# A two-layer trunk on eight cores: first loads in series and in halves, with filler products on TensorE

**Profiler page.** One profiled execution on the slowest core, in us unless ns is written; L12 is line 12 of the kernel. 1 busy time (PEld: TensorE's weight loads), 2 busy tenths in 40 slices (PEclk: granted clock), 3 DMA queues, 4 the chain that ended last, 5 costly groups with the idle time before them and its releaser, 6 DMA issues.

```text
span 2133.1 us, 35473 instructions; the slowest of 8 cores (2118.4 to 2133.1 us)
## 1 busy us (share of the span) xinstructions
PE 1922.8 (90%) x11354; PEld 918.7 (43%) x11354; DVE 970.4 (45%) x1481; ACT 898.7 (42%) x1456; POOL 363.2 (17%) x324
## 2 busy tenths in 40 slices
PE   1789999789999999977899989989976999999997
PEld 0344555334444444434454444444432344444443
DVE  0345454575344343451334534624526744444446
ACT  0366555443121302452665665655665511111133
POOL 0320000330000000003433423333424300000000
PEclk7699999899999999988999999999988999999999
DMA  9702233424243442400111131131131422222004
GB/s 182 169 16 41 40 64 57 80 40 74 52 73 59 80 79 40 79 3 5 40 29 24 37 65 30 35 63 34 30 72 26 80 40 40 40 40 40 1 1 158
DMA packets 40674, 115.14 MB, mean 54 GB/s; under 512 B 7425, under 2 KB 26114, under 8 KB 36018
## 3 DMA queue, kind: packets, MB, share of 16 engines
q0 software_dynamic: 6080, 75.50, 20.8%
q1 hardware_dynamic: 34418, 37.37, 6.6%
HBM read 161.07 MB, written 8.39 MB: 79 GB/s over the span
## 4 chain that ended last, share of the span: by engine, by line
PE 76%; DVE 5%; issue 5%; DMA 4%; ACT 4%; SPq 2%; another core or an unknown queue 2%; POOL 2%; DVEq 0%; ACTq 0%; POOLq 0%
PE ps L448 21%; PE ps L430 20%; PE ps L688 4%; PE ps L739 4%; PE ps L604 3%; PE ps L754 3%; PE ps L534 3%; PE ps L700 3%; PE ps L716 3%; PE ps L777 3%; PE ps L557 3%; DVE U L1179 2%; PE ps L317 2%; DMA U<-U 2%
## 5 line engine op out<-in xcount | busy, mean ns | idle before, releaser
L430 PE MATMUL ps<-hTs,wsl 128*128 128x512 bf16 x1792 | 393.7, 380 | 9.8 <-DVE U L1200 7.2
L894 ACT ACTIVATE U<-ps 128x512 f32<-128x512 f32 x256 | 152.7, 596 | 482.9 <-PE ps L430 482.0
L448 PE MATMUL ps<-U 128*128 128x512 bf16 x1536 | 344.2, 379 | 0.0
L1212 DVE SCALAR_TENSOR_TENSOR xTs<-ps,modv,xTs 128x512 f32<-128x512 f32 x256 | 192.1, 751 | 234.7 <-PE ps L448 234.7
L1200 DVE SCALAR_TENSOR_TENSOR U<-ps,U 128x512 bf16<-128x512 f32 x256 | 177.0, 691 | 243.5 <-ACT U L894 243.1
L430 PEld LDWEIGHTS ps<-hTs,wsl 128*128 128x128 bf16 x1792 | 175.6, 98 | 224.2 <-issue 16.2
L1074 ACT ACTIVATE U<-ps 128x1024 bf16<-128x1024 f32 x224 | 226.7, 1021 | 58.8 <-PE ps L754 47.6
L448 PEld LDWEIGHTS ps<-U 128*128 128x128 bf16 x1536 | 149.2, 98 | 180.9 <-issue 2.6
L739 PE MATMUL ps<-U 128*128 128x256 bf16 (+1 forms) x1152 | 172.5, 274 | 12.0 <-DVE U L1433 11.5
L688 PE MATMUL ps<-hTs,wsl 128*128 128x512 bf16 x512 | 135.8, 393 | 15.1 <-DVE U L1394 14.9
L1412 DVE SCALAR_TENSOR_TENSOR xTs<-ps,modv,xTs 128x512 f32<-128x512 f32 x128 | 94.4, 749 | 102.7 <-PE ps L777 101.9
(11 more groups left out here) (134 smaller groups left out, 2128.9 us busy)
## 6 DMA issues: line engine op xcount, KB each, us to landing
wsl<-wblk POOLq DMA_DIRECT2D x27, 2048.0 KB, 16.5
U<-wblk POOLq DMA_DIRECT2D x8, 2048.0 KB, 15.9
U<-U SPq DMA_DIRECT2D x256, 64.0 KB, 2.0
xTs<-xT SPq DMA_DIRECT2D x4, 2048.0 KB, 21.6
outT<-xTs SPq DMA_DIRECT2D x32, 256.0 KB, 2.4
U<-U SPq DMA_DIRECT2D x256, 8.0 KB
hTs<-wblk POOLq DMA_DIRECT2D x1, 2048.0 KB, 33.5
U<-pos SPq DMA_DIRECT2D x4, 256.0 KB, 8.7
```

The costliest lines, as they stand in the source:

```text
L430: ins = pe.matmul(B.PS[b], w1[:, k * 1024 + j * 128:k * 1024 + (j + 1) * 128], B.hT[:, k, ts_(tb)], start=(k == 0), stop=(k == 7))
L448: ins = pe.matmul(B.PS[b], w2[:, j * 1024 + dch * 128:j * 1024 + (dch + 1) * 128], B.hid[:, j, ts_(tb)], start=(j == 0), stop=(j == 7))
L894: act.activation(B.msq[j % 2], B.PS[b], AF.Square).then_inc(*T.done("msq", l, g, tb, j))
L1212: dve.scalar_tensor_tensor(B.xT[:, dch, ts_(tb)], B.PS[b], gate[:, dch:dch + 1], B.xT[:, dch, ts_(tb)], ALU.mult, ALU.add).then_inc(*T.don ...
```

**Old kernel.**

| what | value |
|---|---|
| time, median of 3 runs | 2133.78 us (2132.3 to 2309.02) |
| the profiled execution | 2134.17 us, span 2133.1 us on core 0 |
| spans of the 8 cores | 2118.4 to 2133.1 us |
| TensorE (PE) busy over the span | 1922.8 us (90%) |
| PE busy 0 to 60 us, in stretches of 10 us | 0.00, 0.00, 7.08, 0.00, 0.00, 4.67 us |
| PE busy 200 to 260 us | 59.80 us |
| granted PE clock 30 to 60 us; 140 to 260 us | 0.55, 0.50, 0.50; 1.00 |
| query and key products of item 0 (L604), 32 from 95.31 us | 6.91 us |

**Reference program.**

```python
c_act = jax.nn.silu(c)
for i in range(DEPTH):                       # 2; x is (8, 2048, 1024) f32
    mod = c_act @ ada_w[i] + ada_b[i]        # 1024 x 6144
    shift_t, scale_t, gate_t, shift_c, scale_c, gate_c = [m[:, None, :] for m in jnp.split(mod, 6, axis=-1)]
    h = rmsnorm(x, norm_g[i, 0]) * (1.0 + scale_t) + shift_t
    if i == 0:
        y = gla_mixer(...)    # h @ w_in gives q, k, v, r and a low-rank gate; chunked gated linear attention; @ w_o
    else:
        y = diff_mixer(...)   # differential softmax attention, 8 heads
    x = x + gate_t * y
    h = rmsnorm(x, norm_g[i, 1]) * (1.0 + scale_c) + shift_c
    y = jnp.square(jax.nn.relu(h @ mlp_w1[i])) @ mlp_w2[i]
    x = x + gate_c * y
return rmsnorm(x, final_g)
```

**Patch.** The small loads now stand ahead of x0, and GpSimd (POOL) waits for x0 before it issues the first weights. Seven blocks (`SPLIT`) are loaded as two halves of 1 MB with a semaphore for each half, and x1, x2 and x3 are issued behind other halves than before. Half of block (0,2) lies in glaB's slot, so that glaB's second half waits until the product with it is done. TensorE gets 16, 12, 24, 20 and 24 products of 512 columns on constants, written to a bank that nobody reads then, around the norm and the rows of the first two blocks. The first norm goes ahead of block (0,0). In GLA items 0 and 1 the sums of squares of quarters 2 and 3 move from behind the first to behind the last value product, and block (0,2) moves behind the decays; ACT and DVE follow in their orders. ACT takes half of the squares of quarter 1.

```diff
+SPLIT = [BIDX[b] for b in (("ada", 0, 0), ("ada", 0, 1), ("ada", 0, 2), ("glaA", 0), ("glaB", 0), ("glaA", 1), ("glaB", 1))]
+H_COUNT = {i: sum(SLOT[j] == SLOT[i] for j in SPLIT if j <= i) for i in SPLIT}
...
 def ada_weights(B, l, nb_, k, half):
-    if SLOT[BIDX[("ada", l, nb_)]] == 3:
-        return B.hT[:, k, 1024 + half * 512:1536 + half * 512]
+    if (l, nb_) == (0, 2):
+        return B.hT[:, k, 1536:2048] if half else B.wsl[1][:, 4096 + k * 512:4608 + k * 512]
+    if BIDX[("ada", l, nb_)] in SPLIT:
+        return B.wsl[SLOT[BIDX[("ada", l, nb_)]]][:, half * 4096 + k * 512:half * 4096 + k * 512 + 512]
     return B.wsl[SLOT[BIDX[("ada", l, nb_)]]][:, k * 1024 + half * 512:k * 1024 + half * 512 + 512]
 
 
+def pe_warm(pe, T, B, count):
+
+    pe.wait_ge(*T.need("cstb"))
+    pe.wait_ge(*T.need("ones"))
+    for _ in range(count):
+        pe.matmul(B.PS[7], B.onesb[:], B.cstb[:], start=True, stop=True)
+
+
 def pe_ada_rows(pe, T, B, free, l, nb_):
-    pe.wait_ge(B.wsem[SLOT[BIDX[("ada", l, nb_)]]], B.wval(BIDX[("ada", l, nb_)]))
+    blk = BIDX[("ada", l, nb_)]
+    pe.wait_ge(B.wsem[SLOT[blk]], B.wval(blk))
     pe.wait_ge(*T.need("cact"))
     pe.wait_ge(*T.need("ones"))
     for half in range(2):
+        if half and l == 0 and nb_ < 2:
+            pe_warm(pe, T, B, 24)
+        if half and blk in SPLIT:
+            pe.wait_ge(B.hsem[SLOT[blk]], B.hval(blk))
         b = ada_bank(l, nb_, half)
         claim(pe, T, free, b, "modrow", l, nb_, half)
         for k in range(8):
...
-        if n == 0:
...
             if n == 7:
                 for k in range(2 * c, 2 * c + 2):
                     pe_norm_step(pe, T, B, free, 1, 1, k)
-            if c == 0 and n in (0, 1):
+            if c == 3 and n in (0, 1):
                 pe_norm(pe, T, B, free, 0, (n + 2,))
-        if n == 0:
-            pe_ada_columns(pe, T, B, free, 0, 2)
         if then:
             pe_gla_decays(pe, T, B, free, m)
+        if n == 0:
+            pe_ada_rows(pe, T, B, free, 0, 2)
+        if then and m % 4 == 0:
+            pe_gla_weights(pe, T, B, "glaA", m // 4, 1)
         for hh in range(2):
             if then:
                 wA = gla_weights(B, m)[0]
-                pe_gla_group(pe, T, B, free, "gq", "gqd", m, hh, wA, 1024, hh * 128)
-                pe_gla_group(pe, T, B, free, "gk", "gki", m, hh, wA, 1024, 256 + hh * 128)
+                pe_gla_group(pe, T, B, free, "gq", "gqd", m, hh, wA[:, 4096:8192], 512, hh * 128)
+                pe_gla_group(pe, T, B, free, "gk", "gki", m, hh, wA[:, 4096:8192], 512, 256 + hh * 128)
             if now:
                 pe_gla_ss(pe, T, B, free, n, hh)
         if n == -1:
             pe_norm(pe, T, B, free, 0, (1,))
         if then:
             if m % 4 == 0:
-                pe_gla_weights(pe, T, B, "glaB", m // 4)
+                pe_gla_weights(pe, T, B, "glaB", m // 4, 0)
             for jj in range(4):
                 pe_gla_group(pe, T, B, free, "gr", "grg", m, jj, gla_weights(B, m)[1], 512, jj * 128)
+        if n == 0:
+            pe_ada_columns(pe, T, B, free, 0, 2)
...
 def pe_program(pe, T, B):
     free = {}
+    pe_warm(pe, T, B, 16)
+    pe_norm(pe, T, B, free, 0, range(1))
+    pe_warm(pe, T, B, 12)
     pe_ada(pe, T, B, free, 0, 0)
-    pe_norm(pe, T, B, free, 0, range(1))
+    pe_warm(pe, T, B, 20)
     pe_ada(pe, T, B, free, 0, 1)
     pe_gla(pe, T, B, free)
     pe_mlp(pe, T, B, free, 0)
...
     act.activation(B.cact[:], B.sm[:, SM_C:SM_C + 8], AF.Silu).then_inc(*T.done("cact"))
-    act_ada(act, T, B, 0, 0)
     for k in range(0, 8, 2):
         act_square(act, T, B, 0, 0, k)
     act_rstd(act, T, B, 0, 0)
+    act_ada(act, T, B, 0, 0)
     act_ada(act, T, B, 0, 1)
...
+def pool_half(pool, T, B, name, half):
+
+    i = BIDX[name]
+    if half == 0 and W_BEFORE[i] is not None:
+        pool.wait_ge(*T.need(*w_free(W_BEFORE[i])))
+    if name == ("glaA", 1):
+        pool.wait_ge(*T.need("h", 0, 3, 7))
+    if name == ("glaB", 0) and half:
+        pool.wait_ge(*T.need("adaps", 0, 2, 0))
+    src = B.wblk_d[i][:, half * 4096:half * 4096 + 4096]
+    sem = (B.wsem, B.hsem)[half][SLOT[i]]
+    if name == ("ada", 0, 2) and half:
+        pool.dma_start(out=B.hT[:, :, 1536:2048], in_=src.rearrange("p (k c) -> p k c", k=8)).then_inc(sem, 16)
+    elif name == ("ada", 0, 2):
+        pool.dma_start(out=B.wsl[1][:, 4096:8192], in_=src).then_inc(sem, 16)
+    else:
+        pool.dma_start(out=B.wsl[SLOT[i]][:, half * 4096:half * 4096 + 4096], in_=src).then_inc(sem, 16)
+
+
 def pool_weights(pool, T, B, first, last):
     for i in range(first, last):
+        if i in SPLIT:
+            pool_half(pool, T, B, BLOCKS[i], 0)
+            pool_half(pool, T, B, BLOCKS[i], 1)
+            continue
         if W_BEFORE[i] is not None:
             pool.wait_ge(*T.need(*w_free(W_BEFORE[i])))
-        if BLOCKS[i] == ("glaA", 1):
-            pool.wait_ge(*T.need("h", 0, 3, 7))
-        if SLOT[i] == 3:
-            pool.dma_start(out=B.hT[:, :, 1024:2048], in_=B.wblk_d[i].rearrange("p (k c) -> p k c", k=8)).then_inc(
-                B.wsem[3], 16)
-        else:
-            pool.dma_start(out=B.wsl[SLOT[i]], in_=B.wblk_d[i]).then_inc(B.wsem[SLOT[i]], 16)
+        pool.dma_start(out=B.wsl[SLOT[i]], in_=B.wblk_d[i]).then_inc(B.wsem[SLOT[i]], 16)
...
+    pool.wait_ge(B.xsem[0], 16)
+    pool_weights(pool, T, B, 0, 2)
     pool_squares(pool, T, B, 0, range(1))
-    pool_weights(pool, T, B, 3, 5)
-    pool_squares(pool, T, B, 0, range(1, 4))
+    pool_weights(pool, T, B, 2, 3)
+    pool.wait_ge(B.xsem[1], 16)
+    pool_half(pool, T, B, ("glaB", 0), 0)
+    pool_squares(pool, T, B, 0, range(1, 2))
+    pool.wait_ge(B.xsem[2], 16)
+    pool_weights(pool, T, B, 4, 5)
+    pool_squares(pool, T, B, 0, range(2, 3))
+    pool_half(pool, T, B, ("glaB", 0), 1)
+    pool_squares(pool, T, B, 0, range(3, 4))
     pool_weights(pool, T, B, 5, m0 + 2)
     pool_squares(pool, T, B, 1, LEAD[1][0:2])
...
     sp.dma_start(out=B.cstf[:], in_=B.cst_d).then_inc(B.cstsem, 16)
-    sp.dma_start(out=B.xT[:, :, ts_(0)], in_=B.xv[:, :, ts_(0)]).then_inc(B.xsem[0], 16)
     sp.dma_start(out=B.waf, in_=B.wa_d).then_inc(B.wasem, 16)
     sp.dma_start(out=B.wa2f, in_=B.wa2_d).then_inc(B.wa2sem, 16)
-    for tb, name in ((1, ("ada", 0, 1)), (2, ("glaB", 0)), (3, ("ada", 0, 2))):
-        sp.wait_ge(B.wsem[SLOT[BIDX[name]]], B.wval(BIDX[name]))
+    sp.dma_start(out=B.xT[:, :, ts_(0)], in_=B.xv[:, :, ts_(0)]).then_inc(B.xsem[0], 16)
+    for tb, name, half in ((1, ("glaA", 0), 1), (2, ("glaB", 0), 0), (3, ("glaB", 0), 1)):
+        i = BIDX[name]
+        if half:
+            sp.wait_ge(B.hsem[SLOT[i]], B.hval(i))
+        else:
+            sp.wait_ge(B.wsem[SLOT[i]], B.wval(i))
         sp.dma_start(out=B.xT[:, :, ts_(tb)], in_=B.xv[:, :, ts_(tb)]).then_inc(B.xsem[tb], 16)
```

More of the change, by code:

```diff
@@ L253, in users @@
             turn = 1 - turn
+    users(("ssq", 0, 0))
     users(*[("ada", 0, part) for part in range(3)])
-    users(("ssq", 0, 0))
     users(*[("ada", 1, part) for part in range(3)])
@@ L267, in gla_banks @@
             users(("gz", m, 0), ("gz", m, 1))
-        if n == 0:
-            users(("ada", 2, 0), ("ada", 2, 1))
         for c in range(4):
@@ L274, in gla_banks @@
                 users(("ssq", 1, 0), ("ssq", 1, 1))
-            if c == 0 and n in (0, 1):
+            if c == 3 and n in (0, 1):
                 users(("ssq", 0, n + 2))
         if n == 0:
-            users(("ada", 2, 2))
+            users(("ada", 2, 0), ("ada", 2, 1))
         for hh in range(2):
@@ L288, in gla_banks @@
             users(("gr", m, 3))
+        if n == 0:
+            users(("ada", 2, 2))
         if n in GLA_ADA_ROWS:
@@ L355, in sq_event @@
 def sq_event(n, tb, k):
-    return ("psq" if n in LEAD or n == 0 and (k % 2 or tb) else "sq", n, tb, k)
+    return ("psq" if n in LEAD or n == 0 and (k % 2 or tb > 1) else "sq", n, tb, k)
 def sq_buffer(B, n, k):
@@ L466, in gla_weights, with pe_gla_weights @@
     return [B.wsl[SLOT[BIDX[(name, it // 4)]]] for name in ("glaA", "glaB")]
-def pe_gla_weights(pe, T, B, name, g):
+def pe_gla_weights(pe, T, B, name, g, half):
     i = BIDX[(name, g)]
-    pe.wait_ge(B.wsem[SLOT[i]], B.wval(i))
+    if half:
+        pe.wait_ge(B.hsem[SLOT[i]], B.hval(i))
+    else:
+        pe.wait_ge(B.wsem[SLOT[i]], B.wval(i))
 def chunk(c):
@@ L527, in pe_gla_out @@
     wB = gla_weights(B, n)[1]
+    if n % 4 == 0 and dchs[0] == 0:
+        pe_gla_weights(pe, T, B, "glaB", n // 4, 1)
     for dch in dchs:
@@ L556, in pe_gla_v @@
     for k in range(8):
-        ins = pe.matmul(B.PS[b], B.hT[:, k, t0:t0 + 128], wA[:, k * 1024 + 512:k * 1024 + 1024],
+        ins = pe.matmul(B.PS[b], B.hT[:, k, t0:t0 + 128], wA[:, k * 512:k * 512 + 512],
                         start=(k == 0), stop=(k == 7))
@@ L636, in pe_gla @@
             pe_gla_out(pe, T, B, free, n - 1, range(6, 8))
-        if n == 0:
-            pe_ada_rows(pe, T, B, free, 0, 2)
         if n == 7:
@@ L641, in pe_gla @@
```

(48 more changed lines are left out.)

**Predicted.** TensorE was taken to bound the kernel once the GLA stages run, with transfers and the conditioning chain holding it up before. Gains of 22.5 + 2.5 - 2 = 23 us gave 2111 us, range 2103 to 2122 us.

**After the run.** The edit saved 0.79% of the run time.

The changed kernel takes 2115.39 us (median of 4 runs, 2114.64 to 2118.66), the kernel before 2132.4 us beside it. The ratio is 0.9921, with a 95% interval of 0.9902 to 0.9941: 17.0 us less.

The account below looks back on a forecast made before the run.

Parts of the forecast that it names:

- the gain reaches the end nearly one for one: Whole kernel: time gained ahead of the GLA stages, where TensorE waits, should reach the end almost one for one.
- The first value product 22.5 us earlier: Head of the kernel: the first big product starts at 61.5 us instead of 84.03, a gain of 22.5 us.
- The scale: Conditioning chain ahead of the norm steps: the scale is ready near 47.5 us instead of 70.
- the 14 us carried over from before: From the scale to the first big product: 14 us, as in the kernel before.
- 2.5 us from the clock at the value products: First 32 value products: filler keeps the clock up, 6.91 us as for query and key products, not 9.49; 2.5 us gained.
- 2 us of stall of the query and key products from the moved norms: Query and key products: the two normalisations moved to a later place may stall them by 2 us.
- The strongest way to the other side: Early transfers: loads in series don't fill the engines, each takes 20.1 or 21.6 us to land; kernel about 2142 us.

**Why the prediction was right: 2111 us forecast, 2115.4 measured.**

**The main cause.** The gain is the order of the early transfers. Before, the weights were issued beside x; x got one 2 KB packet for every 15 KB packet of the weights, 0.79 of 6.74 MB between 5 and 45 us; TensorE's norm products waited until 53 us. With the weights held back until x0, the first quarter of x, had landed, x0 took 11.4 us. In the changed kernel with just that first step undone the first value product came at 87.5 us instead of 63.8, and the time was 2138.9 us instead of 2115.4. In the kernel before with just that step added it came at 63.0 us instead of 83.4, but the next quarter of x then waited, and the time was 2128.2 us. (Positions are medians over the 8 cores of the profiled execution.) The kernel before with the full order of transfers, in whole blocks and without filler, took 2121.0 us and had 11.2 of the 16.5 us that the change gains up to the scores of item 1, the second of the GLA items (157.5 us before, 141.0 after).

**That the gain reaches the end nearly one for one: right for the GLA stages.** The stretch from the scores of item 1 to the attention took 839.9 us before and 838.0 after (mean of the cores).

**The first value product 22.5 us earlier: the mechanism right, the size 19.6.** Two errors in it partly cancelled. The scale, which the norm steps need, was forecast for 47.5 us, and on the slowest core the first norm step began at 56.4 us. x0 landed at 14.3 and not 11 us, and the last half of block (0,1) at 44.1 instead of 40 us. The 24 filler products ahead of its rows outlasted the transfer, and the rows began at 51.1 us. The prediction left the filler out of this sum, the largest miss in it, 7 us on this core. Taken out, it gave back 2.7 us at the first value product and not 7: the rows began straight behind the transfer (46.2 us on one core), but at half the clock, 3.57 us instead of 1.89. Against that, the way from the scale to the first value product took 9.8 us instead of the 14 us carried over from before: POOL was no longer squaring beside DVE's norm steps, which took 0.74 us each instead of 1.52.

**2.5 us from the clock at the value products: mis-sized.** They took 8.61 us instead of 9.49, so 0.9 us. The clock was at 1.00 from 46 to 54 us, in the filler and the rows, and at 0.50 again from 56 to 66 us, while DVE and ACT worked on the norm: filler ahead of that pause did not carry the clock over it.

**2 us of stall of the query and key products from the moved norms: it did not come, and another loss did.** Those of item 1 waited 1.3 us, for ACT's copy of the row of block (0,2), and not for a norm. But the scores of item 0 waited 5.0 us instead of 1.5, because POOL's eight squares of x2 now met DVE's norm steps of quarter 1, one of which took 6.07 us (9.2 us on another core). With these squares put behind the norm steps the wait was 0.7 us and the kernel took 2109.3 us, 6.1 us less. From the first value product to the scores of item 1 the median core took 77.2 us, 74.1 before and 71.1 with the squares put later. The gain up to the scores of item 1 was thus 16.5 us and not 23.

**A gain that the prediction did not have.** From item 1's scores to the end the median core gained another 5.7 us, most of it behind the start of the attention stage (from there to the end 1131.8 us before, 1126.8 after, mean of the cores), which the change does not touch. It came with the filler. Filler alone, in idle time of the kernel before, left the head as it was; the ratio was 0.9984 (0.9973 to 0.9996), the mean span of the cores 2123.4 us instead of 2127.8 over 8 and 11 runs, and the stretch from the attention stage to the end 1125.0 us. In the changed kernel with the squares put later, taking the filler out brought the scores of item 1 3.5 us earlier and still made the kernel slower, 2113.0 us instead of 2109.3 (mean span of the cores 2106.0 instead of 2102.7). In that late stretch less time was spent at the lower clock of 0.5: 48.8 us instead of 57.2 before, and 48.7 with filler alone. How products at the start bring that about is open, and one kernel without filler (the full order of transfers) had 53.7 us at the lower clock and 1128.3 us there too. The slowest core gained less than the median one (19.5 against 22.2 us in the profiled executions), since the cores lie further apart after the change.

**So the sum came near by luck in part.** It had 23 us in the head. The median core gained 22.2 us, of which 16.5 us in the head and 5.7 us behind it, for a reason that the sum did not have.

The strongest way to the other side, loads in series that don't fill the engines, did not happen: x landed in 9.4 us (median), not in 21.6, and between 20 and 50 us the DMA engines were full (share 1.00 to 1.03). Its 2142 us had no sum behind them.

**What to carry to other kernels.**

A load that the first products need and that moves in small packets (x: 2 KB) should have landed before loads in large packets are issued; look at landing times and at packets per queue, not only at the sum of bytes. Do it for every quarter, or the wait only moves to the next one: the first value product gained 20.4 us by that first step alone, and the scores of item 1 only 6.5. Size filler by the landing it waits for, and before moving a run of POOL work with SBUF inputs look up what DVE does at the new time.

**What the runs showed of the hardware that was not expected.**

- Two queues that feed the same DMA engines shared by packets and not by bytes: 387 to 395 packets in one run, 547 to 552 in another, with 12% and 21% of the bytes for x (0.79 of 6.74 MB, 1.11 of 5.21 MB).
- POOL (squares) and DVE (norm steps), both reading x from SBUF, either took turns (each DVE step 1.52 us instead of 0.74) or DVE waited for POOL's whole run: 6.07 us behind six squares, 9.2 us behind eight. In one execution of the changed kernel six cores waited and two took turns. The Trainium skill, SBUF — State Buffer, section Who interferes with whom, calls the port pair that these engines share an exclusive lock. That agrees with a block instead of a slowdown; here the block lasted over several instructions of POOL, and on two cores the step that waited had begun first, 0.6 us ahead of POOL's run (core 0: the step from 85.22 to 94.42 us, POOL's eight squares from 85.85 to 93.86).
- 96 products that nobody reads, in the first 42 us, came with a shorter attention stage about 1000 us later (610.1 instead of 615.0 us) in a kernel whose head was unchanged. The mean span of the cores fell from 2127.8 to 2123.4 us.
